# Merge stage of a hybrid decoder layer: fewer gate weight blocks, and the first fetched gates issued in the stage before

### What is the reference?

```python
    o_a = dsa_attention(q_a, k_a, v_a, q_i, k_i, w_i)
    o_b = causal_attention(q_b, k_b, v_b)
    ...
    o_m = jnp.einsum('bhqm,bmhd->bqhd', p_m, v_m)
    ys = jnp.stack([
        o_a.reshape(b, s, BRANCH_WIDTH) * jax.nn.silu(z_a),
        o_b.reshape(b, s, BRANCH_WIDTH) * jax.nn.silu(z_b),
        o_m.reshape(b, s, BRANCH_WIDTH) * jax.nn.silu(z_m),
    ], axis=0)
    branch = jnp.einsum('nbsw,nwd->nbsd', ys, w_branch[layer])
    gates = jax.nn.sigmoid(
        gate_logits.reshape(b, s, N_BRANCH, D_MODEL).astype(jnp.float32)).astype(x.dtype)
    merged = jnp.einsum('bsnd,nbsd->bsd', gates, branch)
    x = x + merged @ w_out[layer]
```

### What was edited?

The list of weight blocks now holds, for each dc, only the gate weights of branches that have fresh units there: n = 2 for dc 0 to 3, n = 1 and 2 for dc 4 to 6, all three for dc 7. That makes 13 gate blocks of 512 KB instead of 24, and the memory attention's share of the list (dc 0 and 1) is 8 blocks instead of 12. The wait for the matmuls of block dc - 2 moves to the first gate block that is there. The tiles `hg` and `hr` are allocated ahead of the memory attention, and SyncE issues the first three fetches of each path in it; ScalarE issues the fourth and later ones in the merge, as before. The matmuls, the activations and VectorE's work are the same.

```diff
--- before.py
+++ after.py
@@ -1896,14 +1896,30 @@
         wg = ring(es, "wg", [128, 3, 8, 128], BF16, 2)
         wbn = ring(es, "wbn", [128, 3, 4, 128], BF16, 2)
         wo = sbt(es, "wo", [128, 2, 8, 512], BF16)
+        hg = ring(es, "hg", [128, 512], F32, 3)
+        hr = ring(es, "hr", [128, 512], F32, 3)
         f_w = sig("f_w")
         f_b = sig("f_b")
         wo_ready = sig("wo_ready")
+        held_ld = [(first_ld[k].s, first_ld[k].b) for k in range(3)]
+        raw_ld = [(rx_ld[k].s, 48) for k in range(3)]
+
+        def held_stage():
+
+            def sp_held():
+                for u in range(3):
+                    yield 0.5 + 0.1 * u
+                    sp.dma_start(out=hg[u][:], in_=ga_d[:, u, :]).then_inc(held_ld[u][0], 16)
+                    sp.dma_start(out=hr[u][:], in_=gb_d[:, u, :]).then_inc(raw_ld[u][0], 16)
+
+            return {"sp": sp_held()}, lambda: None
+
         merge_blocks = []
         for dc in range(8):
-            for n in range(3):
+            own = [n for n in range(3) if dc >= (7, 4, 0)[n]]
+            for n in own:
                 c0 = C_G + n * 1024 + dc * 128
-                merge_blocks.append((win_d[0:1024, c0:c0 + 128], 8, 128, wg[dc % 2][:, n, :, :], GK_NORM, None, (f_b, (dc - 1) * 12) if dc >= 2 and n == 0 else None))
+                merge_blocks.append((win_d[0:1024, c0:c0 + 128], 8, 128, wg[dc % 2][:, n, :, :], GK_NORM, None, (f_b, (dc - 1) * 12) if dc >= 2 and n == own[0] else None))
             for n in range(3):
                 merge_blocks.append((wbr_d[n * 512:(n + 1) * 512, dc * 128:(dc + 1) * 128], 4, 128, wbn[dc % 2][:, n, :, :], None, f_w if n == 2 else None, None))
         for half in range(2):
@@ -1933,17 +1949,15 @@
             with ExitStack() as ps_:
                 run(part(heads_stage(ps_, [("qm", None, qmT, GC_QM)], [pairs[0], pairs[1], pairs[3]], hT, 4, 128, 0)))
             with ExitStack() as pt:
-                run(part(attention_stage(pt, [(c, h) for c in range(4) for h in range(4)], mem_scores, mem_values, lambda step: (0, 512), 128 ** -0.5, lambda step: None, yT[2])), part(load_stage([], merge_blocks[:12])))
+                run(part(attention_stage(pt, [(c, h) for c in range(4) for h in range(4)], mem_scores, mem_values, lambda step: (0, 512), 128 ** -0.5, lambda step: None, yT[2])), part(load_stage([], merge_blocks[:8])), part(held_stage()))
 
 
         with ExitStack() as pf:
             mT = sbt(pf, "mT", [128, 8, S], BF16)
             sg = ring(pf, "sg", [128, 512], F32, 3)
-            hg = ring(pf, "hg", [128, 512], F32, 3)
             tmp = ring(pf, "tmpf", [128, 512], F32, 2)
             macc = ring(pf, "macc", [128, 512], F32, 2)
 
-            hr = ring(pf, "hr", [128, 512], F32, 3)
             xres = ring(pf, "xres", [128, 512], F32, 5) + [wb[k][:, 2 * a:2 * a + 2, 0:512].rearrange("p a n -> p (a n)").bitcast(F32) for k in range(2) for a in range(4)]
             XR = len(xres)
             oo = ring(pf, "oo", [128, 512], F32, 4)
@@ -1958,15 +1972,13 @@
             o_st = [sig("o_st%d" % k) for k in range(4)]
             units = [(dc, tc, n) for dc in range(8) for tc in range(4) for n in range(3)]
 
-            merge_load, _ = load_stage([], merge_blocks[12:])
+            merge_load, _ = load_stage([], merge_blocks[8:])
 
             held = [m for m, (dc, tc, n) in enumerate(units) if n == 0 and dc < 7]
             raw = [m for m, (dc, tc, n) in enumerate(units) if n == 1 and dc < 4]
             own_gate = [m for m in range(len(units)) if m not in held]
             rank = {m: r for r, m in enumerate(own_gate)}
             fresh = [m for m in own_gate if m not in raw]
-            held_ld = [(first_ld[k].s, first_ld[k].b) for k in range(3)]
-            raw_ld = [(rx_ld[k].s, 48) for k in range(3)]
 
             def pe_merge():
                 for m, (dc, tc, n) in enumerate(units):
@@ -1983,17 +1995,13 @@
 
             def act_held(u):
                 if u < len(held):
-                    if u >= 3:
-                        act.wait_ge(f_p.s, held[u - 3] + 1)
+                    act.wait_ge(f_p.s, held[u - 3] + 1)
                     act.dma_start(out=hg[u % 3][:], in_=ga_d[:, u, :]).then_inc(held_ld[u % 3][0], 16)
                 if u < len(raw):
-                    if u >= 3:
-                        act.wait_ge(f_s.s, rank[raw[u - 3]] + 1)
+                    act.wait_ge(f_s.s, rank[raw[u - 3]] + 1)
                     act.dma_start(out=hr[u % 3][:], in_=gb_d[:, u, :]).then_inc(raw_ld[u % 3][0], 16)
 
             def act_merge():
-                for u in range(2):
-                    act_held(u)
                 for m, (dc, tc, n) in enumerate(units):
                     if m in rank:
                         s = rank[m]
@@ -2013,7 +2021,7 @@
                         act.wait_ge(f_m.s, u_ + 1)
                         pdc, ptc = units[m - 2][:2]
                         act.activation(out=mT[:, pdc, ptc * 512:(ptc + 1) * 512], in_=macc[u_ % 2][:], func=AF.Copy, scale=0.5).then_inc(f_t.s, 1)
-                    if n == 1:
+                    if n == 1 and m > 1:
                         act_held(m // 3 + 2)
                 act.wait_ge(f_m.s, 32)
                 act.activation(out=mT[:, 7, 1536:2048], in_=macc[31 % 2][:], func=AF.Copy, scale=0.5).then_inc(f_t.s, 1)
```

### What does the profiler show before the change?

How to read it: one execution, slowest core, us unless ns; L and a number is a source line. 1 busy time by engine, 2 the same in 40 slices (tenths; PEclk the granted TensorE clock), 3 DMA queues, 4 the chain that set the end, 5 groups by cost and what they waited for, 6 DMA issues and landing times.

```text
span 1329.5 us, 22963 instructions; the slowest of 8 cores (1320.9 to 1329.5 us)
## 1 busy us (share of the span) xinstructions
PE 1097.0 (83%) x6504; PEld 484.8 (36%) x6504; DVE 915.5 (69%) x1338; ACT 865.7 (65%) x1390; POOL 370.9 (28%) x634
## 2 busy tenths in 40 slices
PE   2878888999929967889878865789968778999999
PEld 1532333444404522222544433333324223344434
DVE  5768889999984666777476464597555557776533
ACT  3668887999964678999546755989945832322200
POOL 3443341344337630000354264000000404333200
PEclk9989998999969979999889977999989889999999
DMA  7513320424559010000245311000000546755656
GB/s 209 158 37 77 78 52 1 112 72 131 143 128 183 17 36 1 1 1 1 56 108 155 124 72 64 1 0 1 1 1 1 143 117 193 206 143 153 196 171 233
DMA packets 164921, 118.92 MB, mean 89 GB/s; under 512 B 36160, under 2 KB 142784, under 8 KB 164544
## 3 DMA queue, kind: packets, MB, share of 16 engines
q1 hardware_dynamic: 151552, 93.33, 26.6%
q10 hardware_dynamic: 13248, 24.12, 5.2%
HBM read 88.92 MB, written 24.12 MB: 85 GB/s over the span
## 4 chain that ended last, share of the span: by engine, by line
PE 57%; ACT 13%; DVE 11%; issue 11%; DMA 3%; POOL 2%; SPq 1%; DVEq 1%; ACTq 1%; POOLq 0%
PE bank L325 36%; PE bank L1027 7%; ACT sb_pT L962 4%; PE bank L1041 3%; PE bank L1050 2%; DVE sb_keep L1256 2%; PE bank L1219 2%; PE bank L1205 2%; ACT sb_keep L1303 1%; PE bank L1052 1%; ACT sb_rec L965 1%; DMA sb_keep<-x 1%; DMA zm<-sb_kiT 1%; DMA sb_stg<-w_mem 1%; DVE sb_rec L986 1%
## 5 line engine op out<-in xcount | busy, mean ns | idle before, releaser
L962 ACT ACTIVATE sb_pT<-bank 128x1024 bf16<-128x1024 f32 (+1 forms) x336 | 285.7, 911 | 32.9 <-PE bank L1027 18.6
L325 PE MATMUL bank<-sb_wb,sb_hT 128*128 128x512 bf16 (+3 forms) x1024 | 201.5, 354 | 55.4 <-DVEq L80 34.9
L1357 DVE TENSOR_SCALAR_CACHE_REDUCE sb_keep<-sb_irow,sb_bmid 128x384 bf16<-128x384 f32 (+2 forms) x144 | 169.9, 1246 | 4.2 <-POOL sb_bmid L1320 2.4
L325 PEld LDWEIGHTS bank<-sb_wb,sb_hT 128*128 128x128 bf16 x1024 | 94.5, 102 | 147.9 <-issue 74.6
L274 POOL TENSOR_TENSOR sb_wg<-sb_stg,sb_gk 128x1024 bf16<-128x1024 f32 x24 | 48.9, 2049 | 310.1 <-DMA sb_stg<-w_in 235.9
L973 DVE TENSOR_TENSOR sb_pT<-sb_pT,sb_maskT 128x1024 bf16<-128x1024 bf16 (+3 forms) x160 | 97.1, 627 | 47.2 <-ACT sb_pT L962 46.4
L325 PE MATMUL bank<-sb_yT,sb_wbn 128*128 128x512 bf16 x384 | 97.2, 389 | 16.7 <-DVE sb_macc L2035 8.2
L325 PE MATMUL bank<-sb_hT,sb_wg 128*128 128x512 bf16 x416 | 99.9, 384 | 0.0
L1027 PE MATMUL bank<-sb_qbT,sb_kbT 96*128 96x512 bf16 (+3 forms) x320 | 87.4, 355 | 14.3 <-ACT sb_pT L962 12.6
L274 POOL TENSOR_TENSOR sb_wb<-sb_stg,sb_gk 128x1024 bf16<-128x1024 f32 (+1 forms) x42 | 78.7, 1881 | 59.6 <-DMA sb_stg<-w_in 34.1
L1239 ACT ACTIVATE sb_keep<-bank 128x1024 bf16<-128x1024 f32 (+3 forms) x86 | 76.8, 917 | 22.4 <-PE bank L1205 20.9
(11 more groups left out here) (257 smaller groups left out, 2048.7 us busy)
## 6 DMA issues: line engine op xcount, KB each, us to landing
sb_stg<-w_in SPq DMA_DIRECT2D x68, 512.0 KB, 5.0
sb_keep<-x SPq DMA_DIRECT2D x16, 512.0 KB, 5.9
out<-sb_oo ACTq DMA_DIRECT2D x32, 256.0 KB, 5.1
ga<-sb_maskT SPq DMA_DIRECT2D x28, 256.0 KB, 2.4
sb_hg<-ga ACTq DMA_DIRECT2D x28, 256.0 KB, 3.5
sb_stg<-w_br SPq DMA_DIRECT2D x24, 256.0 KB, 3.3
sb_wb<-x SPq DMA_DIRECT2D x17, 256.0 KB, 6.0
sb_stg<-w_mem SPq DMA_DIRECT2D x8, 512.0 KB, 5.0
```

Of the source, the lines that this page charges most:

```text
L325: inst = pe.matmul(ps_ap, lhsT=lhs_of(kc), rhs=rhs_of(kc), start=(kc == 0), stop=(kc == kch - 1))
L962: act.activation(out=pT[n % NP][:, :, lo:hi], in_=pairs[n % 2][:, :, lo:hi], func=AF.Exp, scale=float(scale)).then_inc(at_p.s, 1)
L1357: dve.tensor_scalar(out=jv[r][:, 0:(i + 1) * 128], in0=row(i), scalar1=mid[:, c:c + 1], scalar2=0.0, op0=ALU.is_ge, op1=ALU.add, accum_out ...
```

### What were the times without the change?

| what | value |
|---|---|
| time before, median of 3 runs | 1328.82 us (1328.69 to 1330.33) |
| the profiled execution: its own time | 1330.71 us |
| its span on the slowest core (core 5), on all cores | 1329.5 us, 1320.9 to 1329.5 us |
| TensorE busy, share of the span | 1097.0 us, 83% |
| VectorE, ScalarE, GpSimd busy | 915.5, 865.7, 370.9 us |
| mean granted TensorE clock, core 5 | 0.941 |
| chain that ended last: TensorE, ScalarE, VectorE, issue | 57%, 13%, 11%, 11% |
| memory attention, then merge with output projection | 1031.5 to 1071.0 us, 1071.0 to 1329.5 us |

### What was predicted before the run?

TensorE was taken to bound the merge stage, so only its stops could pay: 5.6 us at the start plus 2.8 us at block ends, total 8.4 us, so 1328.8 becomes 1320.4 us; predicted 1320.5 us, range 1317.5 to 1324.5.

### What happened to the run time?

Change in run time: -0.62%.

| | before | after |
|---|---|---|
| time, median (range) | 1330.33 us (1328.59 to 1332.62) | 1322.23 us (1318.89 to 1325.33) |
| ratio, 95% interval | | 0.9938 [0.9920, 0.9956] |
| spans of the 8 cores in the profiled execution, mean | 1324.5 us | 1316.3 us |
| merge, from its first matmul to the first of the output projection, mean of 8 cores | 197.0 us | 188.1 us |
| output projection to the end, mean | 59.6 us | 60.2 us |

The kernel is 0.62% faster, about 8 us. Executions in which a whole die ran at a lower clock (one of seven before, two of seven after) are left out of the ratio and the ranges, while the medians are of all seven. The slowest core of the profiled execution after is core 0 (before it was core 5), so single lines are compared across cores, and sums as means of all eight.

A forecast was written before the change was run, and what follows sets the result against it.

The forecast's parts named there:

- The first stop: At the merge stage's start, TensorE idles 3.92 us because tanh waits for the fetched raw gate; all 3.92 us go.
- The stops at block ends: In the merge, two gate casts on GpSimd slow VectorE's second add; blocks 2 and 3 save about 1.1 us each.
- small ones: Smaller TensorE stops in the merge behind the third casts, claimed to give perhaps 0.6 us.
- The stop at the end of the third block: In the merge, blocks 4 to 6 keep two gate casts, so their stops were to stay; no saving counted.
- The slow restart: First 24 merge matmuls after the initial idle time take 7.03 us instead of 5.38; the 1.65 us were counted as saved.
- What was counted as zero: 5.5 MB less of loads, and casts gone from the memory attention, free engines that bound nothing: zero gain.
- A lasting lower clock: Denser merge stage granted 5% less TensorE clock over 258 us, costing 13 us, about 1333 us; slower overall had chance 0.02.

### Why was the prediction right?

The forecast was 1320.5 us, 8.4 us less; measured were 1322.2 us with a ratio of 0.9938 [0.9920, 0.9956], which is 8.2 us less (5.9 to 10.6). That the two agree to 0.2 us is partly luck: the merge alone gave back 8.9 us, and a slower output projection and a later start of the merge took 0.8 of it.

**The main cause.** TensorE bounds the merge, and the change takes stops out of it: in the mean of eight cores the merge went from 197.0 to 188.1 us. Of these 8.9 us, 3.7 are the stop at the stage's start, 3.2 are stops at block ends, and 2.0 lie in neither: some 1.7 of them are matmuls that no longer run at the low clock behind such stops. With the fetches alone moved, the merge took 191.9 us and the first stop was gone; with the gate blocks alone left out it took 191.0 us and the block stops were 5.1 us in place of 8.3. Either alone gave a ratio of 0.9963. In the merge the two savings, 5.1 and 6.1 us, add up to 2.2 us more than both together gave: the fetches alone saved 1.4 us beside the stops themselves and the gate blocks alone 2.2, both together 2.0, and with the gate blocks alone left out the first stop happened to be 0.7 us shorter.

**The first stop: right.** The prediction said that TensorE's 3.92 us of idle time at the stage's start came from tanh waiting for the fetched raw gate, and that all of it would go. It went on all eight cores (before 2.6 to 5.8 us). Moving only the raw fetches removed it too, with VectorE still waiting 3.40 us for the other path's tile. It was the latency of that fetch, issued only behind the barrier, and the 1.28 us table load queued behind it. With the fetch left in place, the stop stayed at 3.0 us in the mean with fewer weight loads beside it, and at 3.0 us with all loads kept and only the casts shortened. How much of the fetch's own time (5.1 to 8.5 us from issue to landing on the eight cores before, 5.1 to 6.8 us with fewer loads) is due to the load and the fetch issued ahead of it was not tested.

The Trainium skill ("ScalarE: Activation LUTs", section "What ACT_TABLE_LOAD costs") gives about 1283 ns for the load itself; the trace agrees, with 1.28 us. It is now hidden beside the first matmuls.

**The stops at block ends: right in kind, a little small in size.** The prediction took 1.1 us off each of two stops and 0.6 us off small ones, 2.8 us in all. The stops at the ends of the first two blocks, where one of two back-to-back casts is gone, went from 2.01 to 0.72 us, 1.3 us each, small ones went too, and the mean sum went from 8.3 to 5.1 us. The stop at the end of the third block, with both casts still there, stayed at 2.01 us, as forecast. That the cause is GpSimd's cast and not the load shows where the loads were kept in full and only the unused casts shortened: the adds took 0.68 and 0.69 us at the block's end in place of 1.94 and 2.20, and the stops fell to 2.6 us.

The Trainium skill ("SBUF — State Buffer", section "Who interferes with whom") says that a `tensor_tensor` with both inputs in SBUF contends with GpSimd's reads, and that contention for the port pair that the two share is "an exclusive lock". The trace agrees: in the kernel after, VectorE's add of two SBUF tiles took 1.94 us beside a cast of 1.90 us that had begun 0.50 us before it, and ended 0.54 us behind that cast, while its product of an SBUF tile with a PSUM bank kept its 0.69 us under one. The timeline of the kernel before, core 5, with a cast from 1103.30 to 1105.20 us, shows the product:

```profile
1103.30 1.90 POOL L274 TENSOR_TENSOR sb_wg<-sb_stg,sb_gk 128x1024 bf16<-128x1024 f32 x1 [2.09 <-DMA sb_stg<-w_in]
...
1104.23 0.69 DVE L2035 SCALAR_TENSOR_TENSOR sb_tmpf<-sb_sg,bank 128x512 f32<-128x512 f32 x1 [1.27 <-PE bank L325]
```

**The slow restart: the mis-sized term.** The prediction counted 1.65 us of slow matmuls behind the first stop, read from one core, and none behind the others. Before the change the first stop brought it on six of eight cores, and a stop at a block end did so on six too. TensorE's timeline of the kernel before, core 1 and then core 0, at the first matmuls behind the first stop:

```profile
1075.85 1.89 PE L325 MATMUL bank<-sb_yT,sb_wbn 128*128 128x512 bf16 x8 [2.59 <-DVE sb_tmpf L2035]
```

```profile
1080.15 3.57 PE L325 MATMUL bank<-sb_yT,sb_wbn 128*128 128x512 bf16 x8 [5.76 <-DVE sb_tmpf L2035]
```

Eight matmuls took 1.89 us behind 2.59 us of idle time, and 3.57 us behind 5.76. And on core 5, behind two equal stops at block ends:

```profile
1102.51 4.44 PE L325 MATMUL bank<-sb_yT,sb_wbn 128*128 128x512 bf16 x12 [2.01 <-DVE sb_macc L2035]
...
1124.35 3.01 PE L325 MATMUL bank<-sb_yT,sb_wbn 128*128 128x512 bf16 x12 [2.01 <-DVE sb_macc L2035]
```

Twelve matmuls took 4.44 us behind the one and 3.01 us behind the other, 1.43 us more. The stretches of the kernel before on core 5 around them (from:to, us, busy time of each engine with its instructions, granted clock, DMA share, GB/s) say what it was:

```profile
1096.00:1101.00 5.00, 4.42 (x20) 1.68 (x18) 3.98 (x3) 1.12 (x2) 3.98 (x2) 1.00 0.46 127
1102.50:1107.00 4.50, 4.49 (x14) 1.70 (x14) 3.13 (x5) 1.26 (x3) 2.91 (x2) 0.62 0.55 179
1124.30:1129.00 4.70, 4.55 (x20) 1.81 (x20) 3.89 (x5) 1.37 (x4) 2.91 (x2) 1.00 0.65 187
```

The granted clock was 1.00 before the stop, 0.62 behind it, and 1.00 behind the next stop of the same length: for most of that stretch the array ran at 1.2 GHz instead of 2.4. Six of eight cores had such a piece before, four after, seven with only the fetches moved, six with only the raw fetches moved, none with only the gate blocks left out and none with only the casts shortened. Counted as the time by which matmuls' starts lay more than 0.22 us apart, the slow matmuls of the merge's first 20 us cost 3.6 us in the mean before and 2.3 after, and the pieces at block ends 0.4 us less. So the clock's part was some 1.7 us, 1.3 behind the first stop and 0.4 where the prediction had nothing; that its single figure of 1.65 comes so near is luck. The other 0.3 us of the 2.0 were not traced.

The Trainium skill ("TensorE: Matmul & The Clock Gate", section "What's actually happening") names the same two rates, 1.2 and 2.4 GHz, for an idle and a busy array. The trace agrees so far as a stretch shows it: a mean of 0.62 fits a change from one to the other on the way.

**What was counted as zero: right.** The prediction gave the smaller loads (5.8 MB less by the profile) and the casts gone from the memory attention no price. From its first matmul to the merge's start that stage took 39.9 us before and 39.5 us after in the mean, and the merge began at 1067.9 and 1068.1 us. In the merge too the bytes bought nothing that shows: with all loads kept and only the casts shortened it took 188.6 us, with the loads gone as well 191.0 us.

**What ate a little.** The output projection took 59.6 us before and 60.2 us after. It starts behind a wait of 3.2 us in both kernels, and single cores differ between 58.5 and 61.5 us with the clock granted in its first 10 us (1.00 on the quickest, 0.70 on the slowest). No instruction of it changed. A lasting lower clock, which the prediction named as the way to a slower kernel, did not come: in the first 20 us of the merge the granted clock was 0.74 to 0.91 before and 0.86 to 0.93 after.

### What carries over to other kernels?

The first instruction behind a barrier that needs a DMA can set the stage's start; if its data is ready long before, issue the fetch in the stage ahead, and look which path the bounding engine really waits for (here one of two). A cast on GpSimd that nobody needs can still cost the bounding engine time, through VectorE's adds of two SBUF tiles: leave it out, and keep the needed ones from standing back to back where such an add closes a block. Price a stop of TensorE on all cores, with the clock of the stretch behind it.

### What did the runs show of the hardware?

- A stop of 2.01 us was followed by twelve matmuls in 4.44 us at one place and in 3.01 us at another on the same core. In the kernel before, the slow piece followed the stop near 1100 us on six cores and no later stop of that length; with the fetches moved, it followed one near 1114 to 1140 us on seven. What picks the stop stays open; no run was made for it.
- With GpSimd's casts of 128x64 in place of 128x1024 (two in 0.55 us), VectorE's adds beside them kept their 0.68 us.
